# Two transformer blocks in one kernel: the first transposes after each change of blocks made as products with the row scale, and four weight units prepared ahead

### What is the reference?

```python
def rmsnorm(x, g):
    xf = x.astype(jnp.float32)
    r = lax.rsqrt(jnp.mean(xf * xf, axis=-1, keepdims=True) + NORM_EPS)
    return (xf * r * g.astype(jnp.float32)).astype(x.dtype)

# block one, its end
y = (o.astype(z.dtype) * jax.nn.silu(z)) @ w_out
x = x + rmsnorm(y, g_post[i])

# block two
mod = cs @ w_ada[l] + b_ada[l]
sh1, sc1, gt1, sh2, sc2, gt2 = [m[:, None, :] for m in jnp.split(mod, 6, axis=-1)]
h = _rmsnorm(x, g_pre_mix[l]) * (1.0 + sc1) + sh1
proj = h @ w_in[l]
...
y = (jax.nn.sigmoid(ga) * ya + jax.nn.sigmoid(gb) * yb) @ w_o[l]
x = x + gt1 * _rmsnorm(y, g_post_mix[l])
h = _rmsnorm(x, g_pre_ffn[l]) * (1.0 + sc2) + sh2
f = jnp.square(jax.nn.relu(h @ w_ff1[l])) @ w_ff2[l]
x = x + gt2 * _rmsnorm(f, g_post_ffn[l])
```

### Which lines change?

At each change of blocks the first unit (k = 0, 1) is no longer transposed and then scaled: TensorE multiplies x by `rstd_diag` (`front_turn`), which transposes and scales in one product, ScalarE rounds it with gain and shift (`front_hi`), and VectorE makes the rest (`front_lo`). Only units 1 to 3 are transposed ahead. The spread of the row scale stands behind these products. The idle products go from 12, 6 and 11 to 0 and 4. The first four weight units of the new part are loaded and split in the residual turn, in buffers of their own (`ext_raw`, `ext_hi`, `ext_lo`), and four sums for the modulation move from the residual turn of r = 1 to the first turn of `w_out`.

```diff
-        IDLE_AT = (12, 6, 11)
+        IDLE_AT = (0, 4)
+        def front_bank(k):
+            return pair[PAIR_B][1] if k else banks[SCORES]
-        X_STATS = (0, 3, 10)
+        X_STATS = (0, 3, 11)
+        NEXT_SPLITS = {0: 4, 1: 5, 2: 6, 3: 7, 5: 8, 6: 9, 7: 10}
-        ADA_OUT = (range(4, 8), range(0, 8), range(0, 8))
+        ADA_OUT = (range(0, 8), range(0, 8), range(0, 8))
...
+            def load_last(r, turn, w, c, w_next, c_next):
+                for s in range(UPT):
+                    load(turn, s, unit_at(w, c, s))
+                    if s < EXT:
+                        load_ext(r, s, unit_at(w_next, c_next, s))
+                for s in range(EXT, UPT):
+                    load(turn + 1, s, unit_at(w_next, c_next, s))
...
 # ScalarE
+            def front_hi(r):
+                act.wait_ge(mod_ready, r)
+                for k in range(KG):
+                    act.wait_ge(front_turned, KG * (r - 1) + k + 1)
+                    act.activation(h_hi[:, k, :], front_bank(k)[:, 0:SEQ], ACT.Identity, bias=pre_shift[:, k:k + 1],
+                                   scale=pre_gain[:, k:k + 1]).then_inc(n_rounded, 1)
...
             def residual_turn(r, turn, p, chunk, n, scratch, y):
                 for s in range(TILE_FROM + 1):
                     split(turn, s + AHEAD)
+                    if s:
+                        act.sem_inc(raw_loaded[s - 1], 16)
+                    if s < EXT:
+                        split_ext(r, turn, s)
                 for t in range(T):
                     square_y(p, t, turn, chunk, n + t, CHUNKS - 1, scratch)
                     y_roots(r, t, n + t + 1)
-                    if t == 0:
-                        split(turn, UPT)
-                    else:
+                    if t:
                         front_root(r)
-                        split(turn, UPT + 1)
                     norm_squares(r, t, y)
                 back_root(r)
+                front_hi(r)
                 norm_row(r)
...
 # VectorE
             def residual_turn(r, turn, p, uses, y):
                 for s in range(TILE_FROM + 1):
-                    split(turn, s + AHEAD)
-                    if r == 1 and s < TILE_FROM:
-                        ada_first(60, s, mod_column(SC1, s // 2, s % 2))
+                    split_last(turn, s + AHEAD)
+                    if s < EXT:
+                        split_ext(r, turn, s)
...
                     add_residual(r, t, y)
-                    if t == 0:
-                        split(turn, UPT)
                 back_stats(r)
-                split(turn, UPT + 1)
                 dve.wait_ge(mod_ready, r)
                 norm_first(r, pre_gain)
-                split(turn, UPT + 2)
...
+            def front_lo(r, gain):
+                for k in range(KG):
+                    rest = norm_tmp[:, 0, k * SEQ:(k + 1) * SEQ]
+                    dve.wait_ge(n_rounded, KT * r + k + 1)
+                    dve.scalar_tensor_tensor(rest, front_bank(k)[:, 0:SEQ], gain[:, k:k + 1], h_hi[:, k, :].bitcast(F32),
+                                             ALU.mult, ALU.subtract).then_inc(n_scaled, 1)
+                    dve.wait_ge(n_scaled, KT * (r - 1) + k + 1)
+                    dve.tensor_scalar(h_lo[:, k, :], rest, pre_shift[:, k:k + 1], None, ALU.add)\
+                        .then_inc(h_lo_ready if k else h_front_ready, 1)
...
             def norm_first(r, gain):
-                norm_scale(r, 0, gain)
-                norm_lo(r, 0)
+                front_lo(r, gain)
                 norm_scale(r, 1, gain)
                 norm_lo(r, 1)
                 norm_scale(r, 2, gain)
...
 # TensorE
+            def front_turn(r, t, k):
+                pe.wait_ge(x_stat, X_STATS[r] + (8 if t else 4))
+                pe.wait_ge(x_new, ((r - 1) * T + t) * CHUNKS + 1)
+                return pe.matmul(front_bank(k)[:, t * P:(t + 1) * P], x[:, t, k * P:(k + 1) * P], rstd_diag[:, t, :],
+                                 start=True, stop=True)
...
                 idle_at_change(r, IDLE_AT[0])
-                for s in range(ahead):
+                for s in range(1, ahead):
                     norm_turned(r, s)
                 idle_at_change(r, IDLE_AT[1])
-                pe.wait_ge(x_stat, X_STATS[r] + 7)
+                for k in range(KG):
+                    front_turn(r, 0, k)
+                for k in range(KG):
+                    front_turn(r, 1, k).then_inc(front_turned, 1)
                 for t in range(T):
                     ins = pe.matmul(pair[PAIR_B][0][:, t * P:(t + 1) * P], ones, rstd_diag[:, t, :],
                                     start=True, stop=True)
                 ins.then_inc(rstd_spread, 1)
-                idle_at_change(r, IDLE_AT[2])
-                for s in range(UPT):
-                    if s:
+                for s in range(UPT):
+                    if s == 0:
+                        front_unit(r, turn, p, use, h)
+                    elif s < EXT:
+                        ext_unit(r, turn, s, p, h)
+                    else:
                         chunk_unit(turn, s, p, use, h)
-                    else:
-                        front_unit(r, turn, p, use, h)
```

More of the change, by code:

```diff
@@ L23 @@
 AHEAD = 3
+EXT = 4
 EPS = 1e-6
@@ L175, in two_block_kernel @@
         with ExitStack() as a:
-            sb("pad_o_gated_t", [P, KT, SEQ], on=a)
+            sb("pad_ext1", [P, PAD_O], on=a)
+            ext_hi1 = sb("ext_hi1", [P, EXT, UNIT], F32R, on=a)
             y1 = sb("y1", [P, T, D], on=a)
-            sq1 = sb("sq1", [P, CH], on=a)
+            ext_lo1 = sb("ext_lo1", [P, EXT, UNIT], F32R, on=a)
+        with ExitStack() as a:
+            sb("pad_raw1", [P, PAD_O + EXT * UNIT + T * D], on=a)
+            ext_raw1 = sb("ext_raw1", [P, EXT, UNIT], on=a)
         with ExitStack() as a:
@@ L204, in two_block_kernel @@
             y2 = sb("y2", [P, T, D], on=a)
-            sq2 = sb("sq2", [P, CH], on=a)
+            sb("pad_ext2", [P, PAD_O], on=a)
+            ext_hi2 = sb("ext_hi2", [P, EXT, UNIT], F32R, on=a)
+            ext_lo2 = sb("ext_lo2", [P, EXT, UNIT], F32R, on=a)
+        with ExitStack() as a:
+            sb("pad_raw2", [P, PAD_O + EXT * UNIT + T * D], on=a)
+            ext_raw2 = sb("ext_raw2", [P, EXT, UNIT], on=a)
         with ExitStack() as a:
             f_t = sb("f_t", [P, D_FF // P * SEQ], on=a)
+        sq1 = sq2 = f_buf[:, 3 * CH:4 * CH]
+        ext_hi, ext_lo = (None, ext_hi1, ext_hi2), (None, ext_lo1, ext_lo2)
+        ext_raw = (None, ext_raw1, ext_raw2)
         f_tok = f_buf[:, 0:T * CH].rearrange("p (t n) -> p t n", t=T)
@@ L239, in two_block_kernel @@
         first_loaded = [sem(f"first_loaded{s}") for s in range(FIRST_BY_K)]
+        ext_loaded = [sem(f"ext_loaded{s}") for s in range(EXT)]
+        front_turned = sem("front_turned")
         first_hi = sem("first_hi")
@@ L395, in unit_of, with count_last, count_ext @@
             return turn * UPT + s
+        def count_last(turn, s):
+            return unit_of(turn, s) + 1 + max(0, s - TILE_FROM + 1)
+        def count_ext(turn, s):
+            return unit_of(turn, TILE_FROM) + 1 + 2 * s
         def used(buf, turn, s):
@@ L422, in load_pair, with load_ext @@
                     load(turn, s, unit_at(w, c, k, UPT // 2))
+            def load_ext(r, s, src):
+                if s == 0 and r == 1:
+                    sp.wait_ge(og_ready, T * (CHUNKS + 1))
+                if s == 0 and r == 2:
+                    sp.wait_ge(mm_done, TURN_WO * UPT)
+                    sp.wait_ge(h_lo_ready, H_WO + UPT)
+                sp.dma_start(two(ext_raw[r][:, s, :], 1), src).then_inc(ext_loaded[s], 16)
+            def load_last(r, turn, w, c, w_next, c_next):
[5 more added lines that the diff above has]
+                    load(turn + 1, s, unit_at(w_next, c_next, s))
             x_tiles = x_in.rearrange("(t p) n -> p t n", p=P)
@@ L460, in _ @@
             load_chunk(TURN_Z_LAST, w_a, CHUNK_KV + CHUNKS)
-            with sp.Fori(0, CHUNKS) as i:
+            with sp.Fori(0, CHUNKS - 1) as i:
                 load_chunk(i + TURN_OUT, w_oa, i)
-            load_chunk(TURN_QI, w_2, CHUNK_QI)
+            load_last(1, TURN_QI - 1, w_oa, CHUNKS - 1, w_2, CHUNK_QI)
             for s in range(2 * UPT):
@@ L501, in _ @@
             load_pair(TURN_YAB_LAST, CHUNKS - 1)
-            with sp.Fori(0, D // CH) as i:
+            with sp.Fori(0, D // CH - 1) as i:
                 load_chunk(i + TURN_WO, w_oo, i)
+            load_last(2, TURN_FF1 - 1, w_oo, CHUNKS - 1, w_f1, 0)
             def write_f(c):
@@ L522, in load_f1 @@
                         read_f(c - 2)
-            for c in range(3):
+            for c in range(1, 3):
                 load_f1(c, c == 2)
@@ L606, in _ @@
                 pool.dma_start(x[:, t, :], x_in[t * P:(t + 1) * P, :]).then_inc(x_again, 16)
+            for n in range(UPT // 2):
+                load_first(40, n, SC1, 14)
             pool.wait_ge(o1_ready, (CHUNKS - 1) * PAIRS_A + 2)
             load_gain(0, g_post)
```

(74 more changed lines are left out.)

### What did one profiled run look like?

The page is one execution under the profiler, slowest core; times in us unless marked ns, Lnnn a source line. Parts: engine busy times, 40 slices in busy tenths (PEclk is TensorE's granted clock), DMA queues, the critical chain, the costliest instruction groups (busy, mean ns, idle before and its releaser), DMA issues.

```text
span 1748.8 us, 24683 instructions
## 1 busy us (share of the span) xinstructions
PE 1735.9 (99%) x8030; PEld 1433.7 (82%) x8030; DVE 1260.5 (72%) x1876; ACT 870.5 (50%) x1197; POOL 224.8 (13%) x446
## 2 busy tenths in 40 slices
PE   9999999999999999999999999999999999999998
PEld 7778878887888888888888888888888888888886
DVE  5798879868988788677678778777765555555555
ACT  6866674544445444444445455444444444444444
POOL 0232402001144233200001100000000000000000
PEclk9999999999999999999999999999999999999999
DMA  9899879554789888898998957999988765555553
GB/s 344 280 345 327 301 259 388 217 173 150 261 254 306 278 272 281 306 304 285 327 314 299 322 173 248 306 324 316 306 287 266 241 218 193 193 193 194 193 193 136
DMA packets 145663, 462.18 MB, mean 264 GB/s; under 512 B 21920, under 2 KB 33840, under 8 KB 144832
## 3 DMA queue, kind: packets, MB, share of 16 engines
q1 hardware_dynamic: 109200, 344.46, 58.6%
q0 software_dynamic: 36256, 116.91, 19.3%
q10 hardware_dynamic: 144, 0.02, 0.0%
HBM read 437.18 MB, written 12.08 MB: 257 GB/s over the span
## 4 chain that ended last, share of the span: by engine, by line
PE 94%; DVE 3%; ACT 2%; issue 1%; DMA 0%; SPq 0%; DVEq 0%; ACTq 0%
PE bank L1751 30%; PE bank L1752 30%; PE bank L1753 30%; PE bank L1788 1%; DVE w_lo L1109 0%; ACT w_hi L677 0%; PE bank L2028 0%; PE bank L2037 0%; DVE x L1170 0%; DMA raw<-in_w_in_a 0%; ACT y L681 0%; PE bank L1816 0%; PE bank L1906 0%; DVE ada_raw L1114 0%; DVE ada_more L1114 0%
## 5 line engine op out<-in xcount | busy, mean ns | idle before, releaser
L1109 DVE TENSOR_TENSOR w_lo<-raw,w_hi 128x1024 fp32r<-128x1024 f32 x605 | 728.5, 1210 | 433.3 <-ACT w_hi L677 429.2
L677 ACT ACTIVATE w_hi<-raw 128x1024 fp32r<-128x1024 f32 x605 | 633.8, 1050 | 736.8 <-PE bank L1753 666.2
L1751 PE MATMUL bank<-w_hi,h_hi 128*128 128x512 f32 x2272 | 889.5, 391 | 2.7 <-DVE w_lo L1253 1.2
L1752 PE MATMUL bank<-w_lo,h_hi 128*128 128x512 f32 x2272 | 884.3, 389 | 0.0
L1753 PE MATMUL bank<-w_hi,h_lo 128*128 128x512 f32 x2272 | 884.3, 389 | 0.0
L1751 PEld LDWEIGHTS bank<-w_hi,h_hi 128*128 128x128 f32 x2272 | 426.5, 188 | 96.3 <-issue 6.4
L1753 PEld LDWEIGHTS bank<-w_hi,h_lo 128*128 128x128 f32 x2272 | 426.4, 188 | 89.2
L1752 PEld LDWEIGHTS bank<-w_lo,h_hi 128*128 128x128 f32 x2272 | 426.6, 188 | 86.7
L1114 DVE CUSTOM_DVE_ANT_0 ada_raw<-ada_raw,cond 128x1024 f32<-128x1024 f32 x160 | 194.5, 1217 | 9.2 <-DMA ada_raw<-in_w_ada 9.2
L549 POOL DMA_DIRECT2D ada_raw<-in_w_ada x160 | 85.4, 534 | 784.8 <-DVE loop_sums L1114 586.4
L402 POOL DMA_DIRECT2D rope_ab<-rot x96 | 47.1, 499 | 142.7 <-DVE rot L1454 141.9
(11 more groups left out here) (240 smaller groups left out, 867.4 us busy)
## 6 DMA issues: line engine op xcount, KB each, us to landing
raw<-in_w_ff SPq DMA_DIRECT2D x256, 512.0 KB, 4.6
raw<-in_w_in SPq DMA_DIRECT2D x176, 512.0 KB, 5.0
ada_raw<-in_w_ada POOLq DMA_DIRECT2D x160, 512.0 KB, 6.2
raw<-in_w_in_a SPq DMA_DIRECT2D x69, 512.0 KB, 6.2
ada_more<-in_w_ada POOLq DMA_DIRECT2D x32, 512.0 KB, 6.2
raw<-in_w_out_a SPq DMA_DIRECT2D x32, 512.0 KB, 6.5
raw<-in_w_o SPq DMA_DIRECT2D x32, 512.0 KB, 5.2
raw<-in_w_moba SPq DMA_DIRECT2D x16, 512.0 KB, 5.6
```

Of the source, the lines that this page charges most:

```text
L677: act.activation(used(w_hi, turn, s), used(raw, turn, s), ACT.Copy).then_inc(hi_ready, 1)
L1109: dve.tensor_tensor(used(w_lo, turn, s), used(raw, turn, s), used(w_hi, turn, s).bitcast(F32), ALU.subtract).then_inc(lo_ready, 1)
L1751: pe.matmul(out_ap, hi, rhs_hi, start=start, stop=False)
L1752: pe.matmul(out_ap, hi, rhs_lo, start=False, stop=False)
```

### How long did it take before?

| | |
|---|---|
| time, median of 3 | 1751.14 us (1750.18 to 1752.04) |
| time of the profiled execution | 1750.48 us |
| its span | 1748.8 us |
| TensorE busy | 1735.9 us, 99% of the span |
| VectorE busy | 1260.5 us, 72% |
| ScalarE busy | 870.5 us, 50% |
| mean DMA rate | 264 GB/s |
| mean granted TensorE clock | 0.998 of full |

### What happened to the run time?

About level: a run takes 0.19% more time than it did.

| | before | after |
|---|---|---|
| time, median | 1750.84 us (16 runs, 1749.90 to 1752.04) | 1753.88 us (16 runs, 1752.15 to 1756.05) |
| ratio | | 1.0019, 95% interval 1.0012 to 1.0025 |
| time of the profiled execution | 1750.48 us | 1753.42 us |
| its span | 1748.8 us | 1751.8 us |
| TensorE busy | 1735.9 us | 1728.4 us |

The kernel became slower by 3.0 us, and the interval lies above 1. TensorE is busy for 7.5 us less, because filler is gone, and that says nothing of the time.

A forecast was written before the change was run, and what follows sets the result against it. The prediction took the chain from one block's last product to the next's first, at both changes, as the bound. Shortening it by 1.2 us twice, 2.4 us in all, with the clock held, gave 1748.7 us, range 1746.9 to 1752.8.

The forecast's parts named there:

- the preparation of four weight units ahead: Residual turn: splits moved ahead leave VectorE's queue, but TensorE waits for none at the change; no time was priced.
- The four modulation sums: Four ada sums go into an earlier turn that has room; no cost was priced.
- The gain of a front: At each change of blocks, the chain behind the second diagonal falls from 3.02 to about 1.8 us, saving 1.2 us.
- The new chain from the second diagonal: At each change: diagonal product, high part, rest, shift and hand-overs to the first wide product, about 1.8 us.
- The first result: TensorE's product of x by the diagonal: about 0.4 us, half of the spread's 0.71 plus its drain.
- ScalarE with its hand-over: ScalarE makes the high part with gain and shift: 0.45 us, half of the pair's 0.91; hand-overs priced apart.
- VectorE's two steps: At each change, VectorE takes the rest in 0.45 us and adds the shift in 0.35 to 0.45.
- the hand-overs: Changes of engine in the new chain at each change of blocks: 0.1 us in all.
- The clock: TensorE's clock holds without filler, more likely than not; a fall loses some 3 to 4 us at each change.
- The strongest rival of the prediction: Without filler TensorE stands, its clock falls from 2.4 to 1.2 GHz at each change: 1755 us; chance of slower 0.21.
- The idle products: The twelve at the head of a change overlap the residual and pay nothing.

### Why was the prediction wrong?

1748.7 us were forecast, in a range of 1746.9 to 1752.8; 1753.88 were measured, ratio 1.0019 (1.0012 to 1.0025).

**The main cause: weights of the first residual turn came late.** The prediction took the preparation of four weight units ahead for free, since TensorE waited for no split at the change of blocks. That step failed. It counted what left VectorE's queue at the change, and not what came into the residual turn before it: four loads of 512 KB on the queue that also brings the turn's own weights, and their splits on ScalarE and VectorE between the turn's own.

The loads were issued between the turn's own from 295 to 302 us. The DMA engines were full in that stretch (390 GB/s from 295 to 318 us). They had been full before as well (412 GB/s from 295 to 312 us), but with five loads of 512 KB under way at 303 us, where there were now ten. A unit of the turn's own then took 13.57 us to arrive, against a median of 6.5 before. From there on VectorE made own low parts and those of the next part in turn, TensorE waited for it three times, and the first residual turn ended 4.06 us later. With the units ahead and the moved sums, and the old transposes and filler, the kernel took 1754.21 us against 1751.05, with the same turn 3.77 us late.

With the loads and splits put behind the turn's own, the turn ended on time: 74.42 us from a point that every variant has, the first transposes of the first output turn, where the kernel before had 74.41 and the changed one 78.47. The bytes were the same in both, so it is their place in the order that costs. That order was no remedy: the kernel still took 1753.23 us, since the four splits then stood ahead of the statistics that the residual waits for.

How much of the 4.06 us is the loads and how much the splits was not tried apart. At the second residual turn the same order of both cost 0.19 us at most, with the load in that place at 9.11 us and the DMA engines at 342 GB/s. In one execution of the changed kernel with its twelve idle products put back, that load took 11.90 us, and TensorE waited there too. As far as these places show, the splits between cost time where a load is late, and not by themselves.

The Trainium skill, "DMA: Bandwidth & Descriptors", section on queues, rings and completion order, says that each DMA engine takes the descriptors of one ring in order. The trace agrees: the twelve loads issued on SyncE's queue from 295 to 317 us landed in the order of their issue, so a load put second waited for what stood ahead.

**The four modulation sums** were said to go into a turn with room. That held: moved alone, they gave 1750.69 us against 1751.03, and the turn ended at 74.40 us.

**The gain of a front was put at 1.2 us and is 0.74.** A front is the stretch from the end of a residual turn to the first wide product of the new part. The mechanism was right: with filler in place, and without the units ahead, both fronts fell from 9.30 and 9.36 us to 8.55 and 8.62. The size was off. The new chain from the second diagonal was priced at 1.8 us and takes 2.28 from the first product on. The first result leaves TensorE after 0.59 us (340.91 to 341.50), not 0.4; ScalarE with its hand-over takes 0.67, not 0.45; VectorE's two steps with the hand-over to TensorE take 1.02 (342.17 to 343.19), where about 0.9 was said. Two things made the prices low. Halves were taken of rows that hold two operations which overlap: the pair of 0.91 us on ScalarE before holds operations of 0.51 and 0.49. And the hand-overs had 0.1 us in all, where the three behind ScalarE's first operation take 0.29.

**The clock.** The prediction took it to hold more likely than not, and priced a fall at 3 to 4 us for each change. The price was wrong, and the clock fell in three of four such places. With no filler at the head, TensorE stood for 2.58 to 2.63 us, and the granted clock went to 0.50 at one of two changes in the changed kernel and at both with the scaled transposes alone. That cost a front 0.48 to 0.80 us (9.04, 9.15 and 9.36 against 8.56), since the transposes take 2.5 to 2.8 us instead of 1.67 but run beside the residual, and the clock was back before the first wide product. It was enough to take most of the fronts' gain: the scaled transposes alone have fronts of 9.15 and 9.36 us, and with filler at the head and behind the spread 8.55 and 8.62. The times, 1751.36 us against 1751.03 and 1749.98 against 1751.05, go the same way but do not settle it, as both intervals hold 1.

The Trainium skill, "TensorE: Matmul & The Clock Gate", section on what is actually happening, says that the array's clock has two states and that idleness brings the lower one. The trace agrees with the two levels, 0.50 and 1.00, and each of the three falls came with TensorE standing, though one such stop of 2.58 us brought none.

**The strongest rival of the prediction named the wrong cause.** It had the time end slower by the clock, at 1755. The time did end slower, near there, by late weights, so its number was luck: putting the twelve idle products back at the head of the changed kernel left it at 1754.20 us.

**The idle products paid for something.** The prediction said that the twelve at the head pay nothing. They overlap the residual, but the clock stayed at 1.00 through the head of the change in every trace that had them there: where twelve transposes follow them, these took 1.73 to 1.76 us, and without them 2.5 to 2.8 in three of the four changes with a gap of 2.6 us.

What stays open: why the clock held at the first change after 2.58 us of standing, and fell in three like cases; and how the 4.06 us divide between the loads and the splits.

### What carries over to other kernels?

Work prepared ahead has to be priced at the place where its data is fetched and worked on: when the DMA engines are full, a load put between others takes the reserve of those behind it, and the slots that hid a median of 6.5 us here didn't hide 13.6. A split that waits for such a load holds up those that stand behind it on its engine. Filler on an idle TensorE is judged by the granted clock of what runs after it, not by whether it overlaps other work. A chain of short steps is priced with its hand-overs, one for each change of engine, and from single operations, not from halves of a merged row.

### What was not expected of the hardware?

A clock can fall without a long stop. In the profiled execution of the changed kernel with the twelve idle products back at the head of each change, TensorE was busy for 0.45, 0.76 and 0.13 of the three microseconds from 340 to 343, with no stop over 1.12 us, and the first unit behind ran at 0.55 of the full clock on the mean from 343.0 to 346.5 us. The second change of the same execution, with like gaps (0.45, 0.71 and 0.18 from 1045 to 1048), kept 1.00.
